# Ones on TensorE ahead of the first norm, a three-part fold, and two sums ahead of the overflow branch, in a two-layer transformer step

## The edit

Three things are changed. TensorE first runs 24 matmuls of ones by ones (128 columns each) into a bank that nobody reads. The first norm's squares are folded in three sums, chunks 0 to 3, chunks 4 and 5, chunks 6 and 7, each with a matmul of its own. At the norms that follow a branch (layer 1's first and the final one) the matmuls of the folded chunk and of chunk 6 stand in front of the branch, and only that of chunk 7 behind it; in the branch, where x changes again, they are repeated.

```diff
--- before.py
+++ after.py
@@ -695,20 +695,41 @@
                         last.then_inc(*filled(key))
                 last.then_inc(*was_read(key))
 
+            def sums_of(l, n, chunks):
+
+                dst = bank(("ss", l, n))
+                for c in chunks:
+                    if c:
+                        pe.wait_ge(sig["sq"], KD * (2 * l + n) + c + 1)
+                    else:
+                        pe.wait_ge(sig["fold"], 2 * l + n + 3)
+                    last = pe.matmul(dst[:, 0:TOK], ones, sq[:, c, :], start=(c == 0), stop=(c == KD - 1))
+                return last
+
             def sums(l, n):
 
                 key = ("ss", l, n)
                 pe.wait_ge(*fill(key, 0 if n else None))
-                dst = bank(key)
-                pe.wait_ge(sig["fold"], 2 * l + n + 1)
-                pe.matmul(dst[:, 0:TOK], ones, sq[:, 0, :], start=True, stop=False)
-                for c in (KD - 2, KD - 1):
-                    pe.wait_ge(sig["sq"], KD * (2 * l + n) + c + 1)
-                    last = pe.matmul(dst[:, 0:TOK], ones, sq[:, c, :], start=False, stop=(c == KD - 1))
-                last.then_inc(*filled(key))
+                sums_of(l, n, (0, KD - 2, KD - 1)).then_inc(*filled(key))
+
+            def warm(n):
+
+                key = ("warm",)
+                pe.wait_ge(*fill(key, 6))
+                for i in range(n):
+                    last = pe.matmul(bank(key)[:, 0:P], ones, ones, start=True, stop=True, skip_group_check=True)
+                    if i == n - 2:
+                        last.then_inc(*filled(key))
+                last.then_inc(*was_read(key))
 
             pe.wait_ge(setup_dve, 1)
-            sums(0, 0)
+            warm(24)
+            key = ("ss", 0, 0)
+            pe.wait_ge(*fill(key))
+            for i in range(3):
+                pe.wait_ge(sig["fold"], i + 1)
+                last = pe.matmul(bank(key)[:, 0:TOK], ones, sq[:, (0, 4, 6)[i], :], start=(i == 0), stop=(i == 2))
+            last.then_inc(*filled(key))
             pe.wait_ge(siluc_ready, 1)
 
             def first(j):
@@ -899,8 +920,10 @@
                     kind, arg = step[0], step[1:]
                     if kind == "norm":
                         n = arg[0]
-                        if l or n:
+                        if n:
                             sums(l, n)
+                        elif l:
+                            sums_of(l, 0, (KD - 1,)).then_inc(*filled(("ss", l, 0)))
                     elif kind == "ada":
                         ada(*arg)
                     elif kind == "ada_turn":
@@ -1231,18 +1254,22 @@
                         pe.wait_ge(sig["flag"], l + 1)
                         over = pe.value_load(flag[0:1, l:l + 1], min_val=0, max_val=1)
                     elif kind == "more":
+                        reads_before = list(reads)
+                        pe.wait_ge(*fill(("ss", l + 1, 0)))
+                        sums_of(l + 1, 0, (0, KD - 2))
                         with pe.If(over != 0):
                             for b in range(8):
-                                pe.wait_ge(bank_read[b], reads[b])
+                                pe.wait_ge(bank_read[b], reads_before[b])
                             for kind, *arg in more_steps():
                                 moe(l, kind, arg)
                             for b in range(8):
                                 pe.wait_ge(more_read[l][b], more_reads[l][b])
                             pe.wait_ge(more_sig[l]["fold"], KD - 3)
                             pe.wait_ge(more_sig[l]["sq"], KD)
+                            sums_of(l + 1, 0, (0, KD - 2))
                     else:
                         moe(l, kind, arg)
-            sums(DEPTH, 0)
+            sums_of(DEPTH, 0, (KD - 1,)).then_inc(*filled(("ss", DEPTH, 0)))
 
 
         @block.sync
@@ -1745,8 +1772,17 @@
                     ins.then_inc(dve_step, 1)
                     dve.wait_ge(dve_step, dve_steps())
 
-            for c in range(1, KD - 2):
-                fold(c, sig["sq"], 0)
+            for c in range(1, 4):
+                dve.wait_ge(sig["sq"], c + 1)
+                ins = tt(sq[:, 0, :], sq[:, 0, :], sq[:, c, :], ALU.add)
+                if c == 3:
+                    ins.then_inc(sig["fold"], 1)
+                else:
+                    ins.then_inc(dve_step, 1)
+                    dve.wait_ge(dve_step, dve_steps())
+            for c in (4, 6):
+                dve.wait_ge(sig["sq"], c + 2)
+                tt(sq[:, c, :], sq[:, c, :], sq[:, c + 1, :], ALU.add).then_inc(sig["fold"], 1)
 
             def first(j):
 
```

## What the kernel has to compute

```python
def rmsnorm(x, g):
    xf = x.astype(f32)
    y = xf * lax.rsqrt(jnp.mean(xf * xf, axis=-1, keepdims=True) + EPS)
    return y.astype(x.dtype) * g

def layer_step(x, mod, ...):
    sh1, sc1, g1, sh2, sc2, g2 = jnp.split(mod, 6, axis=-1)
    o, new = mix_layer(modulate(rmsnorm(x, n1), sh1, sc1), ...)   # attention A, attention B, SSD
    x = x + g1 * o
    x = x + g2 * hier_moe(modulate(rmsnorm(x, n2), sh2, sc2), ...)  # 16 experts, top group, top 2
    return x, new
...
# layer 0, layer 1, then
y_prompt = rmsnorm(xp, final_norm_g)
y_sample = rmsnorm(xs, final_norm_g)
```

## The kernel as it stood

| | |
|---|---|
| time, median of 3 | 790.47 us (789.52 to 792.25) |
| the profiled execution | 791.01 us, its span 789.2 us |
| PE busy | 745.9 us (95%), 3972 matmul passes |
| DVE busy | 587.2 us (74%) |
| ACT busy | 489.0 us (62%) |
| POOL busy | 54.0 us (7%) |
| chain that ended last | PE 73%, DVE 14%, ACT 8%, issue 4%, DMA 1% |
| PE in the first of 40 slices | 4 tenths |
| HBM | 182.79 MB read, 235 GB/s over the span |

### Its profile

One profiled execution on the slowest core, in us unless ns is written; L12 is line 12 of the kernel. 1 busy time (PEld: TensorE's weight loads), 2 busy tenths in 40 slices (PEclk: granted clock), 3 DMA queues, 4 the chain that ended last, 5 costly groups with the idle time before them and its releaser, 6 DMA issues.

```text
span 789.2 us, 10845 instructions
## 1 busy us (share of the span) xinstructions
PE 745.9 (95%) x3972; PEld 567.6 (72%) x3972; DVE 587.2 (74%) x962; ACT 489.0 (62%) x812; POOL 54.0 (7%) x36
## 2 busy tenths in 40 slices
PE   4999999899999999999999999989999999999995
PEld 2557877457966888888765678745698788888874
DVE  4258676986666899999764577969675789999965
ACT  3044894484456877777534279557555787787752
POOL 0000642000000000000000046200000000000000
PEclk9999999999999999999999999999999999999998
DMA  9963033977338899999762112475741189999902
GB/s 364 424 234 107 5 130 139 423 274 286 108 114 361 313 373 357 354 375 362 309 258 84 54 54 52 189 320 191 286 149 66 56 307 365 375 367 375 372 26 83
DMA packets 33488, 186.24 MB, mean 236 GB/s; under 512 B 5136, under 2 KB 6288, under 8 KB 16400
## 3 DMA queue, kind: packets, MB, share of 16 engines
q1 hardware_dynamic: 33424, 185.42, 62.1%
HBM read 182.79 MB, written 2.62 MB: 235 GB/s over the span
## 4 chain that ended last, share of the span: by engine, by line
PE 73%; DVE 14%; ACT 8%; issue 4%; DMA 1%; ACTq 0%; DVEq 0%; SPq 0%
PE psum L841 22%; PE psum L870 11%; PE psum L933 8%; PE psum L964 7%; PE psum L1166 5%; PE psum L893 3%; PE psum L671 3%; PE psum L819 2%; DVE att L2124 1%; DVE xbc L1983 1%; ACT split L1354 1%; PE psum L1034 1%; PE psum L707 1%; DVE xbc L1980 1%; PE psum L722 1%
## 5 line engine op out<-in xcount | busy, mean ns | idle before, releaser
L1924 DVE TENSOR_TENSOR split<-ring,split 128x2048 fp32r<-128x2048 f32 x96 | 219.9, 2290 | 26.8 <-ACT split L1468 25.4
L1468 ACT CAST split<-ring 128x2048 fp32r<-128x2048 f32 x96 | 183.6, 1912 | 21.9 <-PE psum L870 14.5
L841 PE MATMUL psum<-split,y_hi 128*128 128x512 f32 x512 | 160.8, 395 | 0.4 <-ACT selT L1441 0.4
L841 PEld LDWEIGHTS psum<-split,y_hi 128*128 128x128 f32 x512 | 93.7, 188 | 18.6 <-issue 0.4
L841 PE MATMUL psum<-split,y_lo 128*128 128x512 f32 x256 | 100.1, 391 | 0.0
L964 PE MATMUL psum<-ring_r,hT_hi 128*128 128x512 f32 x216 | 74.4, 399 | 0.0
L870 PE MATMUL psum<-split,hidT 128*128 128x512 f32 x256 | 69.8, 394 | 1.8 <-DVE hidT_lo L1929 1.8
L933 PE MATMUL psum<-hT,ring 128*128 128x384 f32 x192 | 67.5, 497 | 1.0 <-DVE hT L1793 0.9
L2354 POOL TENSOR_TENSOR ud<-const,da_hi 128x1024 fp32r<-128x1024 f32 x12 | 31.0, 2602 | 421.6 <-DVE da_lo L2017 420.8
L870 PEld LDWEIGHTS psum<-split,hidT 128*128 128x128 f32 x256 | 47.3, 188 | 14.3 <-DVE hidT_lo L1929 4.8
L841 PEld LDWEIGHTS psum<-split,y_lo 128*128 128x128 f32 x256 | 48.0, 188 | 10.2
(11 more groups left out here) (295 smaller groups left out, 1353.6 us busy)
## 6 DMA issues: line engine op xcount, KB each, us to landing
ring<-in_w_gu SPq DMA_DIRECT2D x64, 1024.0 KB, 6.2
ring<-in_w_ada SPq DMA_DIRECT2D x40, 1024.0 KB, 7.0
ring<-in_w_down SPq DMA_DIRECT2D x32, 1024.0 KB, 6.0
ring<-in_w_rows SPq DMA_DIRECT2D x12, 1024.0 KB, 5.1
ring<-in_first SPq DMA_DIRECT2D x8, 1024.0 KB, 15.2
ring<-in_w_out SPq DMA_DIRECT2D x8, 1024.0 KB, 5.2
ring<-in_w_xbc SPq DMA_DIRECT2D x8, 800.0 KB, 8.9
par<-in_par SPq DMA_DIRECT2D x1, 1728.0 KB, 14.0
```

The costliest lines, as they stand in the source:

```text
L841: last = pe.matmul(dst, x[:, g, t, :], w[:, j, :], start=(t == 0 and i == 0), stop=(t == KD - 1 and i == 2))
L1468: act.copy(splits[unit_split(n)][:, 0, :], slot(key)).then_inc(raised("whi", l, p), 1)
L1924: tt(lo, slot(unit_key(l, p, n)), hi.bitcast(F32), ALU.subtract).then_inc(raised("wlo", l, p), 1)
```

## On the chip

New time over old: 1.0039, so close to no change.

| kernel | median us | ratio to the kernel before, 95% interval | mean granted clock | time lost at half speed, us |
|---|---|---|---|---|
| before (beside the changed kernel) | 790.85 | | | |
| changed | 794.46 | 1.0039 [1.0021, 1.0056] | 0.9887 | 9.0 |

The change made the kernel slower, by 3.6 us in the medians; by the ratio it is 3.1 us (0.0039 x 790.85), and its interval reaches from 1.7 to 4.4 us. The granted clock is TensorE's, as a share of 2.4 GHz, averaged over each execution's span and then over the executions; the last column is (1 - clock) x span, averaged in the same way. For the kernel before these two stand in the table of the experiments (0.9936 and 5.1 us).

A forecast was written before the change was run, and what follows sets the result against it. The prediction took the start to be bound by the chain of squares, folds, sums and rstd: logarithm 2.65 us earlier, perhaps 0.2 us lost to weights, later norms about 0, so 790.5 less 2.5 is 788.0 us, range 786.7 to 790.0.

The forecast's parts named there:

- The first norm's logarithm 2.65 us earlier: First norm: squares end at 9.81 us, a last two-pass sum takes 0.88 us, logarithm starts near 11.35 instead of 14.01 us.
- 8.4 us: Kernel start: the 48 passes on ones were to end near this time, before the first fold is done.
- An earlier start moves everything: Behind the first norm: TensorE is busy without a gap, so the logarithm's 2.65 us carries through; 2.5 us counted.
- less 0.2 us for the weights of the modulation's second block: First modulation: the DMA is full (share 1.01), so the second block may land only just in time, costing perhaps 0.2 us.
- a stretch without a gap: Behind the first norm: TensorE is busy 8.00 of 8 us, the ground for an earlier start moving everything.
- Moving two sums forward gives about 0: Two later norms: ScalarE's logarithm is held by its own branch, not by the sums, so moving them gains about 0.
- The way to a slower kernel that the prediction named: Weight loads hold the ones until near 11.7 us; TensorE's branch costs 0.9 us at both later norms: 792.3 us; slower 0.06.

## Looking back

### Why the prediction was wrong

The forecast was 788.0 us, 2.5 us faster; measured were 794.46 us, 3.6 us slower (ratio 1.0039, interval 1.0021 to 1.0056).

**The main cause.** The moved sums opened idle time on TensorE at the norm behind layer 0's branch, where it had been hidden, and behind that idle time the granted clock fell to 0.50, 1.2 GHz. In the profiled executions the stretch from ScalarE's last square before that norm to its first cast behind the projection took 27.06 us instead of 22.93 us. The later norms' part alone, with the old start, took 797.16 us against 792.05 us of the kernel before, 5.1 us more. With the sums put back in their old PSUM bank and the idle time filled with matmuls that nobody reads, the stretch took 23.44 us, and the whole kernel's ratio was 1.0015 (0.9999 to 1.0032). Over all executions the time lost at half speed, (1 - granted clock) x span, rose from 5.1 to 9.0 us; in the two profiled executions about 1 us of the difference lies behind the final sums, where TensorE has nothing left to do and it costs nothing. The start, which was to bring the gain, brought next to nothing against this: the modulation's third block started at 21.64 us, against 21.42 us before.

**The first norm's logarithm 2.65 us earlier: right in mechanism, nearly in size.** It started at 11.57 us instead of 14.01 us, 2.44 us earlier. The matmuls of ones ended at 9.07 us, not 8.4 us, and the sums ran at full speed. With the warm-up and the fold alone the ones ended at 8.52 us and the logarithm started at 11.11 us, 2.9 us earlier.

**"An earlier start moves everything", less 0.2 us for the weights of the modulation's second block: the step that failed first.** It rested on a stretch without a gap that begins at 22.00 us; ahead of it the kernel before had TensorE idle, 0.42 us before the second block at 16.50 us among others. The weights landed 1.45 us after TensorE was ready for them (DMA share 1.01 in that stretch), and this was no mere loss of 1.45 us: TensorE, busy for 1.75 of the 3.80 us ahead of 16.2 us, went on at half speed until 19.7 us. At the third block, at 21.64 against 21.42 us, all of the gain was gone. The fall is not in every execution: in the trace of the kernel with the same start and the later sums in their old bank the clock held there (1.00 from 14.7 to 17.9 us) and the third block started at 19.72 us. With the warm-up and the fold alone, and ones multiplied in the waits ahead of the second block, the clock held: the third block started at 20.20 us, 1.2 us earlier than before the change, and the kernel took 789.95 us against 791.44 us. So the start is worth 1.2 to 1.5 us with its waits filled, and not 2.5 us; a second wait for weights, 0.64 us, stands behind it.

**What the start alone does not show.** With the warm-up and the fold alone, nothing filled, the kernel took 792.56 us, 1.1 us more than before the change. That is not the price of the start: the third block started at 21.16 us, 0.3 us earlier. The loss came at layer 1's first norm, whose matmuls were where they had always been: TensorE was idle for 1.09 us ahead of the sums and for 2.02 us in the middle of them, the clock fell, and the stretch named above took 25.85 us instead of 22.93 us. With the waits of the start filled it took 22.46 us. So the 2.6 us between these two kernels are mostly not the start's: in the traces, which lie 3.8 us apart, 1.0 us arose by the third block and 3.4 us at layer 1. A 16 KB transfer of instructions runs into the 2.02 us of idle time; added code may have moved where such a transfer falls due, which no run tests.

**"Moving two sums forward gives about 0": the step that failed second.** It was right that ScalarE's own branch, 2.75 and 2.41 us, was what ended last there, and that earlier sums win nothing. It was overlooked that TensorE's branch costs as much, and had been hidden: the branch stood behind the long row of the experts' matmuls, and the sequencer went through it while these were still running, so that only 0.87 us and 0.21 us of idle time showed. Behind two short sums that have to wait for their data little hides it: 2.35 and 1.88 us. Ten matmuls of 512 bf16 columns queued ahead of it hid it again. A 16 KB transfer of instructions on queue q8 began at 403.32 us in the kernel before, while the experts' matmuls ran on until 405.06 us, and at 405.92 us in the changed kernel, 0.6 us before the idle time began. The last sum became the last to come, so that ScalarE's logarithm waited for it, and the clock fell behind the first of the two. The way to a slower kernel that the prediction named had this branch, but priced it at the 0.87 us that showed, and without the clock. The Trainium skill, page "Runtime: NRT & Kernel Launch", section "Instruction fetch mechanics", says that a taken branch to a target outside the pages held forces a fetch before execution can go on; the traces agree as far as they go, with 2.19 to 2.36 us of idle time on TensorE over the skipped code of layer 1, and no run here varied the length of the code that is skipped.

**What was not seen at all: the bank.** PSUM banks are handed out in turn. Picking the sums' bank earlier in the program made it the bank of the projection's second chunk. Alone, with no matmul moved, that cost 5.1 us (796.57 against 791.44 us), with a wait of 2.52 us and the clock falling behind it. In the changed kernel the wait is there too (1.67 us in the trace), but putting the sums back in their old bank moved the median by 0.2 us only, 794.46 to 794.27 us. The wait shrinks when TensorE is late anyway (0.87 us with the later norms' part alone), and the clock had fallen already. The executions spread by several us, so a share of up to some 2 us is not excluded; in the traces the stretch at layer 1 was 2.0 us shorter with the old bank, 25.06 us.

**What stays open.** The parts don't add: the later norms' part alone costs 5.1 us, the start alone 1.1 us, and both together 3.6 us. The start alone has an idle time of its own at layer 1 that the changed kernel has not, and the bank's wait differs with what stands before it; how much each of the branch, the bank and the clock costs in the changed kernel is not separated. How often the clock falls at the start is not known either; four traces have that start unfilled, and three of them show the fall. The falls of the clock at 255, 470 and 535 us in the changed kernel stand in stages where the change touches nothing; in one stretch ahead of such a fall, 466 to 470 us, TensorE was busy for 3.06 of 4.00 us. The kernel before has one of that kind, at 81.7 us. In the eight profiled executions, falls between 464 and 535 us stand only where the clock had fallen at layer 1's first norm (four of five), and in none of the three where it had held there. Whether an earlier fall makes a later one likelier, eight executions don't settle, and the executions of one kernel differ in it (granted clock 0.983 to 0.994 for the changed kernel).

The Trainium skill, page "TensorE: Matmul & The Clock Gate", section "What's actually happening", says that the array's clock is half when it has been idle and full when it has been busy, and nothing between. The trace agrees: the stretches stand at 1.00 or 0.50, and a sum's two passes take 0.91 or 1.65 us.

### What to carry to other kernels

Ahead of moving a few matmuls, look at what their old place hid: a branch behind a long row of queued matmuls showed 0.2 to 1.5 us in these traces, behind two short ones 1.9 to 2.4 us. Price a new gap on TensorE not by its length alone but with the slow stretch that can follow it, 1.2 to 2.1 us each here, and where the gap can't be closed, fill it: with eight small matmuls in the waits of the start the third block came 1.0 us earlier. Where a part is measured alone, compare its trace stage by stage with the kernel before: here the start alone lost its 1.1 us 400 us behind the edit, in a stage that the edit doesn't name. Where buffers are handed out in program order, moving one request renumbers its neighbours; list the numbers before and after, since one changed bank alone cost 5.1 us.

### What the runs showed of the hardware

- At the very start TensorE runs slowly though the record says 1.00: the kernel before took 1.62 us for two passes at 10.19 us with a granted clock of 1.00 in the page's row, against 0.88 us late in the kernel. The record misses this, so durations have to be compared.
- A pass of 128 columns on ones took 0.13 us at full speed (12 passes in 1.58 us).
- An untaken body is not free: with two short sums ahead of it TensorE was idle 2.19 to 2.36 us at layer 1, and ScalarE 2.75 us in the kernel before, each jumping over the code of the overflow steps.
- TensorE can also stand idle in the middle of straight code: 2.02 us between two matmuls of layer 1's sums in the kernel with the start alone, from 404.77 us on, with a 16 KB transfer of instructions from 404.46 to 405.44 us.
- Matmuls of 512 bf16 columns queued ahead of the branch (nine recorded, 2.11 us) hid it at layer 1; at the final norm 0.21 us of idle time were left.
